# Mixture-of-experts trunk: experts of 129 to 192 tokens as one job with five matmul passes on each weight load, selections at the loop's head, and another order at the end of small jobs

## The chip, the cores and the metric

The kernel runs on one core of one Trainium2 chip. The metric is device time of one execution in microseconds (us). Before the change it is 1621.49 us, the median of three runs (1620.41 to 1622.36). The profile comes from one further execution, which took 1617.88 us; its span from the first to the last instruction is 1616.1 us.

## What is computed

Two residual layers over 256 tokens of width 1024. Each layer mixes (windowed attention beside a Fourier branch, one input and one output projection) and then applies a channel mixer. Layer 0 has a dense SwiGLU, layer 1 a mixture of eight experts, of which every token uses two:

```
logits = (t @ w_router)                      # 256 tokens, 8 experts
top_vals, top_idx = lax.top_k(logits, 2)
top_w = jax.nn.softmax(top_vals, axis=-1)
gates = sum(one_hot(top_idx, 8) * top_w[..., None], axis=1)
for e in range(8):
    out = out + gates[:, e:e+1] * (silu(t @ e_gate[e]) * (t @ e_up[e])) @ e_down[e]
```

The hidden width is 3584. All arrays are float32. The expert part holds most of the weights: 3 x 1024 x 3584 numbers, 44 MB, for each expert.

## The kernel before

**Precision.** TensorE multiplies in its fast fp32 format, so every number is split into a high part and a low remainder. A product of two split numbers takes three matmuls: high by high, high by low, low by high. ScalarE writes a weight's high part (`split_hi`, line 834), VectorE the remainder (`split_lo`, through line 1119).

**Granules.** Weights come in granules of 128 x 2048 numbers, 1 MB, by one DMA each on SyncE's queue (line 293). There are six raw slots (`RAW`) and three slots of split weights (`SPL`). ScalarE may split a granule only when TensorE has used the granule three before it (`w_used`); a DMA into a raw slot waits until VectorE has written the remainder of the granule six before (`slot_free`), and every sixth one also until TensorE has used that granule (`used_raw`), since one granule of six can be multiplied unsplit from its raw slot.

**Jobs.** The experts' tokens are packed into jobs of up to 128 tokens. A table that VectorE writes after the router tells each job's expert and its class; all engines loop over the jobs and branch on the class. An expert with more than 128 tokens gets a second job for the rest, after the eight first jobs; the second job is wide only if the expert has more than 192 tokens. Every job streams its expert's 42 granules: in this text g0 to g41 of a job. g0 and g1 are the gate weights of the first 512 hidden columns, g2 and g3 the up weights; then, six times, two gate granules of the next chunk, two down granules of this one, two up granules of the next; at last two down granules. So there are seven chunks.

**Wide jobs** (65 to 128 tokens, `swiglu`): three matmul passes on each 512-column block, 12 matmuls a granule, and four transposes a chunk (line 594). **Small jobs** (up to 64 tokens, `packed`): the high and low parts of 64 tokens fill the 128 stationary columns together, so a block needs two passes, 8 matmuls a granule. The pairs of rows are added while they are turned: `fold_T`, eight matmul records by a constant matrix, once for the gate and once for the up product. The SiLU (line 1037) follows the gate's fold, and VectorE's product `act_full` follows the up product's fold.

**Between jobs.** TensorE gathers the next job's tokens by a selection matrix (`gather`, two halves, 16 matmul records each); ScalarE and VectorE split them (`x_hi`, `x_lo`). It scatters a finished job's result in the next job behind g1 (`scatter_last`, after two copies on ScalarE), and VectorE adds it to x. VectorE makes the selections of the next job in the middle of the first three chunks: the way back (`select_slots`, line 1436), new slot numbers, the way in (`select_tokens`, line 1429). Each job begins with a one-number SiLU on ScalarE that has its table loaded (line 1088).

**Order at the places of the change.** Every engine runs its own list in order. In a small job ScalarE's list begins: y copies, split g2, gate copy, split g3, SiLU, split g4, split g5, and then for each chunk up copy, split g7, and so on. VectorE's: remainders g2, g3, two adds to x, remainder g4, two adds, remainder g5, first chunk. At the end ScalarE splits g41, copies the up product, splits the next job's g0, and only then splits the activation; VectorE likewise puts g41 and the next job's g0 ahead of the activation's remainder.

## Time and profile before

| What | Value |
|---|---|
| Median of three runs | 1621.49 us |
| Profiled execution | 1617.88 us |
| Its span | 1616.1 us, 20046 instructions |
| TensorE matmuls busy | 1504.2 us (93%), mean granted clock 0.975 |
| VectorE busy | 1149.1 us (71%) |
| ScalarE busy | 977.5 us (60%) |
| Read from memory | 466.94 MB, 290 GB/s over the span |

The jobs run from about 498 us to the end, so two thirds of the time are theirs. Busy time of matmuls counts each from its start to its modelled end, and consecutive ones overlap: their pace is the distance of their starts, not the busy mean. The granted clock is a share of 2.4 GHz; 0.5 is 1.2 GHz. In the trace `hT` is the job's split tokens, `actT` the split activation, `zs` the small jobs' scratch rows, `probs` the wide jobs' scratch, the selections and y; PEld is the weight load of TensorE.

### The profile page before, as it was taken

Reading aid. Unit: us, or ns where it says so; the run is one execution under the profiler, and the core shown is the slowest. Engines: PE = TensorE matmul, PEld = TensorE weight load, DVE = VectorE, ACT = ScalarE, POOL = GpSimd, SP = SyncE. Lnnn points to the kernel's source line nnn. Section 1 sums busy time; section 2 is a strip of 40 time slices with the busy share of each in tenths; the row PEclk is TensorE's granted clock in tenths of the full one; section 3 lists DMA queues with packets and bytes.
Section 4 is the critical chain, followed back from the end, with each engine's and each line's share of the span. In section 5 each row is a group of like instructions: output and inputs, shape, how many; then the busy total and the mean of one; then the engine's idle time right before and its main releaser. Section 6 shows DMA issues by size and latency. Waiting matters only on the chain.

```text
span 1616.1 us, 20046 instructions
## 1 busy us (share of the span) xinstructions
PE 1504.2 (93%) x6758; PEld 1170.7 (72%) x6759; DVE 1149.1 (71%) x931; ACT 977.5 (60%) x892; POOL 13.3 (1%) x26
## 2 busy tenths in 40 slices
PE   7979999989887998999999999999999999999998
PEld 5768888867665766767887887666667887666665
DVE  4655444445646877877887887787887987777877
ACT  3725333434524766677776776676676776667665
POOL 0010000000000000000000000000000000000000
PEclk9989999999788999999999999999999999999999
DMA  9265555543105999999998998999899998899896
GB/s 342 84 115 186 203 184 182 181 155 118 53 0 203 367 394 337 375 395 326 373 372 312 334 360 328 330 393 391 321 394 382 331 359 329 332 393 376 324 393 264
DMA packets 199521, 468.35 MB, mean 290 GB/s; under 512 B 7463, under 2 KB 9639, under 8 KB 199368
## 3 DMA queue, kind: packets, MB, share of 16 engines
q1 hardware_dynamic: 198368, 464.76, 78.1%
q0 software_dynamic: 1120, 3.25, 1.5%
q8 instruction: 16, 0.26, 0.1%
q14 instruction: 9, 0.07, 0.0%
q10 hardware_dynamic: 8, 0.00, 0.0%
HBM read 466.94 MB, written 1.05 MB: 290 GB/s over the span
## 4 chain that ended last, share of the span: by engine, by line
PE 65%; DMA 13%; DVE 10%; issue 6%; ACT 5%; SPq 0%; DVEq 0%; ACTq 0%
PE bank L426 63%; DMA raw<-in_e_up_dram 9%; DVE wlo L1119 6%; ACT whi L834 4%; DMA raw<-in_e_down_dram 4%; PE bank L594 1%; DVE xs L1119 1%; PE bank L447 1%; DVE hT L1119 1%; DMA raw<-in_w_in_dram 1%; DVE actT L1119 0%; DVE probs L1119 0%; PE bank L557 0%; ACT probs L919 0%; SPq L293 0%
## 5 line engine op out<-in xcount | busy, mean ns | idle before, releaser
L1119 DVE TENSOR_TENSOR wlo<-raw,whi 128x2048 fp32r<-128x2048 f32 x404 | 921.2, 2290 | 321.7 <-ACT whi L834 320.1
L834 ACT ACTIVATE whi<-raw 128x2048 fp32r<-128x2048 f32 x404 | 770.2, 1915 | 370.5 <-PE bank L426 245.8
L426 PE MATMUL bank<-whi,hT 128*128 128x512 f32 (+1 forms) x2112 | 740.0, 402 | 46.1 <-DVE wlo L1119 35.0
L426 PE MATMUL bank<-wlo,hT 128*128 128x512 f32 (+1 forms) x1392 | 548.3, 394 | 0.0
L426 PEld LDWEIGHTS bank<-whi,hT 128*128 128x128 f32 x2112 | 403.7, 192 | 152.9 <-DVE wlo L1119 61.5
L426 PEld LDWEIGHTS bank<-wlo,hT 128*128 128x128 f32 x1392 | 268.1, 193 | 51.7 <-issue 2.1
L426 PE MATMUL bank<-whi,actT 128*128 128x512 f32 x752 | 265.3, 407 | 17.6 <-DVE actT L1119 17.6
L426 PEld LDWEIGHTS bank<-whi,actT 128*128 128x128 f32 x752 | 141.8, 189 | 64.0 <-issue 23.5
L426 PE MATMUL bank<-wlo,actT 128*128 128x512 f32 x472 | 186.1, 394 | 0.0
L426 PE MATMUL bank<-raw,zs 128*128 128x512 f32 x288 | 129.4, 592 | 0.0
L426 PEld LDWEIGHTS bank<-wlo,actT 128*128 128x128 f32 x472 | 89.3, 189 | 23.2 <-issue 4.3
L426 PEld LDWEIGHTS bank<-cst,zs 128*128 128x128 f32 x704 | 95.2, 194 | 14.3 <-issue 7.7
L426 PE MATMUL bank<-cst,zs 128*128 128x64 f32 (+1 forms) x704 | 99.2, 285 | 0.0
L426 PEld LDWEIGHTS bank<-raw,zs 128*128 128x128 f32 x288 | 54.6, 189 | 54.7 <-issue 51.7
L952 ACT ACTIVATE actT<-bank 128x512 fp32r<-128x512 f32 x35 | 20.3, 598 | 58.1 <-PE bank L594 58.1
L1119 DVE TENSOR_TENSOR xs<-bank,xs 128x512 f32<-128x512 f32 x52 | 33.5, 683 | 21.9 <-PE bank L426 21.9
L426 PE MATMUL bank<-probs,hs 128*128 128x128 f32 x320 | 41.2, 285 | 3.7 <-DVE probs L1429 3.7
L426 PE MATMUL bank<-probs 128*128 128x512 f32 (+2 forms) x86 | 40.3, 610 | 3.5 <-DMA probs<-in_norm_mix_dram 2.2
L426 PEld LDWEIGHTS bank<-probs,hs 128*128 128x128 f32 x320 | 39.8, 200 | 4.5 <-DVE probs L1429 3.8
L447 PE MATMUL bank<-cst,hs 128*128 128x128 f32 x96 | 20.7, 402 | 22.4 <-DVE hs L1157 15.1
L965 ACT ACTIVATE probs<-bank 128x512 f32<-128x512 f32 x35 | 20.2, 598 | 35.2 <-PE bank L426 35.2
L447 PEld LDWEIGHTS bank<-cst,hs 128*128 128x128 f32 x96 | 17.9, 211 | 26.2 <-issue 25.5
(152 smaller groups left out, 605.9 us busy)
## 6 DMA issues: line engine op xcount, KB each, us to landing
raw<-in_e_gate_dram SPq DMA_DIRECT2D x128, 1024.0 KB, 9.2
raw<-in_e_up_dram SPq DMA_DIRECT2D x126, 1024.0 KB, 9.7
raw<-in_e_down_dram SPq DMA_DIRECT2D x126, 1024.0 KB, 7.1
raw<-in_ffn_gate_dram SPq DMA_DIRECT2D x14, 1024.0 KB, 5.1
raw<-in_ffn_up_dram SPq DMA_DIRECT2D x14, 1024.0 KB, 5.0
raw<-in_ffn_down_dram SPq DMA_DIRECT2D x14, 1024.0 KB, 4.8
raw<-in_w_in_dram SPq DMA_DIRECT2D x10, 1024.0 KB, 7.7
raw<-in_w_out_dram SPq DMA_DIRECT2D x8, 1024.0 KB, 7.3
```

The costliest lines, as they stand in the source:

```text
L426: return nc.tensor.matmul(o, a, b, start=start, stop=stop)
L447: m = nc.tensor.transpose(bank[k // 2][:, (k % 2) * SEQ + t * P:(k % 2) * SEQ + (t + 1) * P], hs[:, t, k * P:(k + 1) * P], ident)
L594: m = nc.tensor.transpose(bank[2 + t][:, b * P:(b + 1) * P], actg[:, t, b * P:(b + 1) * P], ident)
L834: nc.scalar.activation(whi[:, off % SPL, :], raw[:, off % RAW, :], ACT.Copy).then_inc(hi_ready, count)
L952: nc.scalar.activation(actThi[:, t].rearrange("p b s -> p (b s)"), bank[2 + t][:], ACT.Copy).then_inc(f.hi, 2 // tiles)
L965: nc.scalar.activation(actg[:, t, :], bank[t][:], ACT.Silu).then_inc(f.silu, 2 // tiles)
L1119: return nc.vector.tensor_tensor(o, a, b, op)
```

## The change

**One job for 129 to 192 tokens.** The table now has one job for each expert of up to 192 tokens and a third class, 2, for 129 to 192. Such a job (`tailed`) multiplies each granule three times for its first 128 tokens and twice for the 64 others, which lie packed as in a small job: 20 matmuls a granule. The tail has its own gather, folds, activation, result rows and scatter. Semaphores `tl_act`, `tl_dve` and `tl_pe` order it, and the two other classes raise them by a whole job's steps at their end (`no_tail`). An expert of more than 192 tokens still gets a second, small job.

**Selections.** The next job's way in, and the tail's, are made at the head of every job; VectorE's remainder of g2 follows them, ahead of the branch. The way back is made behind g5, ahead of the first chunk.

**Small jobs' order.** ScalarE splits g4 ahead of the SiLU. At the end the up copy stands ahead of g41's split, and the activation's parts and the next tokens ahead of the next job's g0 and g1.

**ScalarE's one-number SiLU** stands ahead of the job loop.

```diff
-NJ = 12
+NJ = 10
 HALFP = P // 2
+SLOTS = 2 * P
+FULL = P + HALFP
...
+TAIL_ACT, TAIL_DVE, TAIL_PE = 4 * JF + 3, 2 * JF + 7, 2 * JF + 5
...
+            def tailed(n, after_gate0, before_last, y_free, tokens):
+                base, n7 = n * JOBG + moe_base, n * JF
+                def main(w, half, to_bank, first=False):
+                    for b in range(4):
+                        k = 4 * half + b
+                        if first:
+                            tokens(k)
+                        mm3(bank[to_bank][:], xT[:, k, :, 0], xT[:, k, :, 1], *w[b], half == 0 and b == 0,
+                            half == 1 and b == 3)
+                def extra(w, half, to_bank):
+                    for b in range(4):
+                        k = 4 * half + b
+                        mm(bank[to_bank][:], xtailP[:, k, :], w[b][0], half == 0 and b == 0, False)
+                        m = mm(bank[to_bank][:], xtailP[:, k, :], w[b][1], False, half == 1 and b == 3)
+                    m.then_inc(w_used, 1)
+                def blocks(i):
+                    return [block_of((moe_base + i) % SPL, b) for b in range(4)]
+                def proj(g, i, half, to_bank):
+                    pe.wait_ge(lo_ready, g + 1)
+                    main(blocks(i), half, to_bank)
+                    extra(blocks(i), half, to_bank + 1)
+                def fold_T(rows_, to_bank):
+                    for b in range(4):
+                        m = mm(bank[to_bank][:, b * HALFP:(b + 1) * HALFP], rows_[:, b * P:(b + 1) * P], fold, True, True)
+                    m.then_inc(tl_pe, 1)
+                def gate_T(j):
+                    pe.wait_ge(tl_act, n * TAIL_ACT + 4 * j + 2)
+                    fold_T(gcopy, 1)
+                def up_T(j):
+                    pe.wait_ge(tl_act, n * TAIL_ACT + 4 * j + 4)
+                    fold_T(ucopy, 3)
+                def down2(j, g, i, half, first, last):
+                    pe.wait_ge(lo_ready, g + 1)
+                    pe.wait_ge(mo.lo, (n7 + j) * 2 + 2)
+                    w = blocks(i)
+                    for kk in range(2):
+                        for c in range(2):
+                            b = 2 * half + kk
+                            mm3(bank[4 + c][:], actThi[:, 0, b, :], actTlo[:, 0, b, :], *w[2 * kk + c],
+                                first and half == 0 and kk == 0, last and half == 1 and kk == 1)
+                    pe.wait_ge(tl_dve, n * TAIL_DVE + 2 * j + 5)
+                    for kk in range(2):
+                        for c in range(2):
+                            b = 2 * half + kk
+                            mm(bank[6 + c][:], atailK[:, b, :], w[2 * kk + c][0], first and half == 0 and kk == 0, False)
+                            m = mm(bank[6 + c][:], atailK[:, b, :], w[2 * kk + c][1], False, last and half == 1 and kk == 1)
+                    m.then_inc(w_used, 1)
+                pe.wait_ge(lo_ready, base + 1)
+                main(blocks(0), 0, 0, True)
+                pe.wait_ge(tl_dve, n * TAIL_DVE + 1)
+                for k in range(KD):
+                    for t in range(TT):
+                        m = mm(bank[3][:, k * HALFP:(k + 1) * HALFP], hs[:, t, k * P:(k + 1) * P], selGT[:, t, :],
+                               t == 0, t == TT - 1)
+                m.then_inc(tl_pe, 1)
+                pe.wait_ge(lo_ready, base + 2)
+                main(blocks(1), 1, 0, True)
+                pe.wait_ge(tl_dve, n * TAIL_DVE + 2)
+                extra(blocks(0), 0, 1)
+                extra(blocks(1), 1, 1)
+                after_gate0()
+                proj(base + 2, 2, 0, 2)
+                gate_T(0)
+                proj(base + 3, 3, 1, 2)
+                def body(j, first):
+                    g = base + 4 + j * 6
+                    pe.wait_ge(mo.silu, (n7 + j + 1) * 2)
+                    pe.wait_ge(tl_act, n * TAIL_ACT + 4 * j + 3)
+                    proj(g, 4, 0, 0)
+                    act_T(mo, 1, n7 + j)
+                    up_T(j)
+                    proj(g + 1, 5, 1, 0)
+                    if first:
+                        y_free()
+                    down2(j, g + 2, 6, 0, first, False)
+                    down2(j, g + 3, 7, 1, False, False)
+                    proj(g + 4, 8, 0, 2)
+                    gate_T(j + 1)
+                    proj(g + 5, 9, 1, 2)
+                body(0, True)
+                with pe.Fori(1, JF - 1) as j:
+                    body(j, False)
+                j = JF - 1
+                before_last(0)
+                act_T(mo, 1, n7 + j)
+                up_T(j)
+                pe.wait_ge(tl_act, n * TAIL_ACT + 4 * j + 3)
+                before_last(1)
+                for half in range(2):
+                    down2(j, base + JOBG - 2 + half, JOBG - 2 + half, half, False, True)
+                pe.wait_ge(xlo_s, (n + 1) * 2 + 2)
+                pe.wait_ge(tl_act, n * TAIL_ACT + TAIL_ACT)
+                scatter(selST, ytail, 0, tl_pe)
+                pe.wait_ge(tl_dve, n * TAIL_DVE + TAIL_DVE)
...
                 gate_copy(0, base + 2)
                 sp_(3)
+                sp_(4)
                 silu(0)
-                sp_(4)
                 sp_(5)
...
                 silu(j + 1)
+                up_copy(JF - 1, base + JOBG - 2)
                 sp_(11, j)
-                up_copy(JF - 1, base + JOBG - 2)
+                act_hi(JF - 1, 0)
+                before_last(0)
+                before_last(1)
+                sp_(JOBG - 12, 2)
+                sp_(JOBG - 11, 2)
+            def tailed(n, lap0, start, before_last):
+                base, n7 = n * JOBG + moe_base, n * JF
+                def sp_(i, extra=0, count=1):
+                    split_hi(base + i + extra * 6, moe_base + i, lap0 + i // RAW + extra, count)
+                def up_rows(j):
+                    act.wait_ge(w_used, base + 4 + j * 6)
+                    copy(ucopy, bank[3][:], tl_act)
+                def gates(j, granules):
+                    act.wait_ge(w_used, granules)
+                    nc.scalar.activation(actg[:, 0, :], bank[0][:], ACT.Silu).then_inc(mo.silu, 2)
+                    copy(gcopy, bank[1][:], tl_act)
+                def silu_tail(j):
+                    act.wait_ge(tl_pe, n * TAIL_PE + 2 * j + 2)
+                    nc.scalar.activation(sgT.rearrange("p b s -> p (b s)"), bank[1][:, 0:256], ACT.Silu).then_inc(tl_act, 1)
+                def hi_tail(j):
+                    act.wait_ge(tl_dve, n * TAIL_DVE + 2 * j + 4)
+                    nc.scalar.activation(atailP[:, :, 0, :], actf[:, :, 0:HALFP], ACT.Copy).then_inc(tl_act, 1)
+                start()
+                sp_(2)
+                act.wait_ge(tl_pe, n * TAIL_PE + 1)
+                nc.scalar.activation(xtail[:, :, :, 0], bank[3][:].rearrange("p (k s) -> p k s", k=KD),
+                                     ACT.Copy).then_inc(tl_act, 1)
+                gates(0, base + 2)
+                sp_(3)
+                silu_tail(0)
+                sp_(4)
+                sp_(5)
+                with act.Fori(0, JF - 1) as j:
+                    up_rows(j)
+                    sp_(6, j)
+                    actT_hi(mo, 1, n7 + j)
+                    sp_(7, j)
+                    hi_tail(j)
+                    gates(j + 1, base + j * 6 + 6)
+                    sp_(8, j)
+                    sp_(9, j)
+                    sp_(10, j)
+                    silu_tail(j + 1)
+                    sp_(11, j)
+                j = JF - 1
+                up_rows(j)
                 sp_(JOBG - 12, 2)
                 before_last(0)
-                act_hi(JF - 1, 0)
+                actT_hi(mo, 1, n7 + j)
                 before_last(1)
+                hi_tail(j)
                 sp_(JOBG - 11, 2)
+                act.wait_ge(w_used, base + JOBG)
+                for c in range(2):
+                    copy(ytail[:, c * 512:(c + 1) * 512], bank[6 + c][:], tl_act)
...
+            nc.scalar.activation(warm, eps, ACT.Silu)
             with act.Fori(0, njobs) as n:
-                wide = read_wide(act, n)
-                nc.scalar.activation(warm, eps, ACT.Silu)
+                kind = read_class(act, n)
...
                 sp_(5)
-                chunk(0)
-                for i, m in enumerate(middle):
-                    chunk(i + 1, m)
-                with dve.Fori(1 + len(middle), JF - 1) as j:
+                way_back()
+                with dve.Fori(0, JF - 2) as j:
                     chunk(j)
-                act_full(JF - 1)
+                j = JF - 2
+                act_full(j)
+                sp_(7, j, 2)
+                act_lo(j, 2)
+                for i in (8, 9, 10):
+                    sp_(i, j)
+                act_full(j + 1)
+                act_lo(j + 1, 0)
+                sp_(11, j)
+                before_last(0)
+                before_last(1)
+                sp_(12, j)
+                sp_(13, j)
+            def tailed(n, start, way_back, before_last):
+                base, n7 = n * JOBG + moe_base, n * JF
+                def sp_(i, extra=0):
+                    split_lo(base + i + extra * 6, moe_base + i)
+                def product_tail(j):
+                    dve.wait_ge(tl_act, n * TAIL_ACT + 4 * j + 3)
+                    dve.wait_ge(tl_pe, n * TAIL_PE + 2 * j + 3)
+                    tt(actf[:, :, 0:HALFP], bank[3][:, 0:256].rearrange("p (b s) -> p b s", b=4), sgT,
+                       ALU.mult).then_inc(tl_dve, 1)
+                def lo_tail(j):
+                    dve.wait_ge(tl_act, n * TAIL_ACT + 4 * j + 5)
+                    tt(atailP[:, :, 1, :], actf[:, :, 0:HALFP], atailP[:, :, 0, :].bitcast(F32),
+                       ALU.subtract).then_inc(tl_dve, 1)
+                def chunk(j):
+                    act_mul(mo, 1, n7 + j, base + j * 6 + 4)
+                    sp_(6, j)
+                    actT_lo(mo, 1, n7 + j)
+                    product_tail(j)
+                    sp_(7, j)
+                    lo_tail(j)
+                    for i in (8, 9, 10, 11):
+                        sp_(i, j)
+                dve.wait_ge(tl_act, n * TAIL_ACT + 1)
+                tt(xtail[:, :, :, 1], bank[3][:].rearrange("p (k s) -> p k s", k=KD), xtail[:, :, :, 0].bitcast(F32),
+                   ALU.subtract).then_inc(tl_dve, 1)
+                sp_(3)
+                start(0)
+                sp_(4)
+                start(1)
+                sp_(5)
+                way_back()
+                select_slots(selST, tmpT2, sidx[:, 2:3], tl_dve, link)
+                with dve.Fori(0, JF - 1) as j:
+                    chunk(j)
+                j = JF - 1
+                act_mul(mo, 1, n7 + j, base + JOBG - 2)
                 sp_(JOBG - 6, 1)
                 before_last(0)
-                act_lo(JF - 1, 0)
+                actT_lo(mo, 1, n7 + j)
+                product_tail(j)
                 before_last(1)
+                lo_tail(j)
                 sp_(JOBG - 5, 1)
+                for t in range(TT):
+                    for c in range(2):
+                        dve.wait_ge(tl_pe, n * TAIL_PE + 2 * JF + 2 * t + c + 2)
+                        add_x(2 * t + c, t, c, tl_dve)
...
+                def way_back(idx, more=1):
+                    select_slots(selS, tmpS, idx, gst_s, lambda m: link(m, more))
                 def x_next(half):
                     x_lo(n + 1, half)
+                def no_tail():
+                    dve.sem_inc(tl_dve, TAIL_DVE - 1)
+                steps[0] = start_steps
+                link(nc.vector.tensor_scalar(iota, iota, float(SLOTS), None, ALU.add))
+                select_tokens(selGT, tmpT, iota[:, 0:HALFP], tl_dve, link, gslotT, HALFP)
+                select_tokens(selG, tmpS, iota, sel_s, link)
+                if_steps = steps[0]
+                split_lo(n * JOBG + moe_base + 2, moe_base + 2)
...
+                nc.vector.tensor_scalar(sidx, sidx, float(SLOTS), None, ALU.add)
...
+    c[:, C_FIRST:C_FIRST + NE] = e * SLOTS
+    c[:, C_MORE:C_MORE + NE] = (NE - e) * SLOTS - FULL
```

In this cut the old last lines of `packed` stand as context in the new `tailed`, since both end alike. The branches on the class are left out.

## Rows read from the trace of the kernel before

**Rows 1.** The page's chain of work that ended last, shares of the span by engine.

```profile
PE 65%; DMA 13%; DVE 10%; issue 6%; ACT 5%; SPq 0%; DVEq 0%; ACTq 0%
```

**Rows 2.** One line's instructions: count, ns min/median/max, first and last start, form.

```profile
L1037 ACT ACTIVATE zs<-bank x42: 361/366/388, 513.5 to 1594.8; 128x256 f32<-128x256 f32 x42
L952 ACT ACTIVATE actT<-bank x35: 593/598/601, 148.6 to 1359.4; 128x512 fp32r<-128x512 f32 x35
```

**Rows 3.** Timeline: start, duration, engine, line; ScalarE's table load at four jobs' heads.

```profile
1119.05 1.28 ACT L1088 ACT_TABLE_LOAD   x1
1238.43 1.28 ACT L1088 ACT_TABLE_LOAD   x1
1367.05 1.28 ACT L1088 ACT_TABLE_LOAD   x1
1488.10 1.28 ACT L1088 ACT_TABLE_LOAD   x1
```

**Rows 4.** Stretches: us; PE, PEld, DVE, ACT, POOL busy; granted clock, DMA share, GB/s.

```profile
905.68:922.85 17.17, 17.17 (x78) 14.21 (x77) 15.71 (x12) 12.48 (x8) 0.00 (x0) 1.00 0.98 366
1164.75:1180.73 15.98, 15.18 (x67) 10.98 (x66) 13.04 (x10) 11.13 (x11) 0.00 (x0) 1.00 1.04 394
1132.00:1137.00 5.00, 2.70 (x7) 2.10 (x8) 5.00 (x4) 2.21 (x2) 0.00 (x0) 0.76 0.50 153
1142.00:1146.50 4.50, 4.50 (x17) 2.87 (x16) 3.81 (x4) 3.42 (x3) 0.00 (x0) 1.00 0.27 49
```

**Rows 5.** Timeline of the head of the small job that begins at 1119.

```profile
1128.27 1.28 DVE L1119 TENSOR_TENSOR xs<-bank,xs 128x512 f32<-128x512 f32 x2
1129.74 0.39 ACT L1037 ACTIVATE zs<-bank 128x256 f32<-128x256 f32 x1 [3.71 <-PE bank L426]
1130.02 3.70 ACT L834 ACTIVATE whi<-raw 128x2048 fp32r<-128x2048 f32 x2
1131.96 2.29 DVE L1119 TENSOR_TENSOR wlo<-raw,whi 128x2048 fp32r<-128x2048 f32 x1 [2.41 <-ACT whi L834]
1134.30 0.60 PE L426 MATMUL bank<-whi,hT 128*128 128x512 f32 x1 [2.70 <-DVE wlo L1119]
1134.53 3.76 SPq L293 DMA_DIRECT2D raw<-in_e_gate_dram  x2
1137.69 1.14 PE L426 MATMUL bank<-cst,zs 128*128 128x64 f32 x8
1140.56 3.60 PE L426 MATMUL bank<-raw,zs 128*128 128x512 f32 x8
1144.47 1.07 SPq L293 DMA_DIRECT2D raw<-in_e_down_dram  x2
```

**Rows 6.** Timeline of the end of the small job before it.

```profile
1111.63 2.29 DVE L1119 TENSOR_TENSOR wlo<-raw,whi 128x2048 fp32r<-128x2048 f32 x1
1115.00 0.47 PE L426 MATMUL bank<-whi,actT 128*128 128x512 f32 x1 [2.25 <-DVE actT L1119]
```

**Rows 7.** Timeline of the kernel's last scatter, which has nothing beside it.

```profile
1608.53 3.69 PE L426 MATMUL bank<-probs 128*128 128x512 f32 x8 [1.25 <-ACT probs L867]
1612.26 0.69 DVE L1119 TENSOR_TENSOR xs<-bank,xs 128x512 f32<-128x512 f32 x1 [0.17 <-PE bank L426]
```

**Rows 8.** Groups of VectorE's selections: busy us, mean ns, idle before.

```profile
L1436 DVE SCALAR_TENSOR_TENSOR probs<-probs,small 128x256 f32<-128x256 f32 x18 | 7.9, 478 | 0.0
L1429 DVE SCALAR_TENSOR_TENSOR probs<-probs,small 128x128 f32<-128x128 f32 x20 | 6.1, 348 | 0.4
```

**Rows 9.** Timeline of a wide job's first chunk: VectorE's product, then the transposes.

```profile
887.73 0.68 DVE L1119 TENSOR_TENSOR probs<-bank,probs 128x512 f32<-128x512 f32 x1
888.47 0.66 PE L594 MATMUL bank<-cst,probs 128*128 128x128 f32 x4 [0.44 <-DVE probs L1119]
```

**Rows 10.** TensorE's first matmul of the first job, and the instruction queue of the page.

```profile
500.79 0.79 PE L426 MATMUL bank<-whi,hT 128*128 128x512 f32 x1 [4.55 <-issue]
q8 instruction: 16, 0.26, 0.1%
```

157 lines of the change are left out of this document (85 added, 72 removed).

## Prediction

> **What bounds the kernel now.** I read the page's chain first [rows 1]: TensorE holds 65% of it and the DMAs 13%. So no one engine is the answer, and the stages have to be taken apart. The second view is the count of two lines that only one class of job runs [rows 2]. The small jobs' SiLU ran 42 times, seven times a job: six small jobs. The copy behind the transposes ran 35 times; the dense layer has 2 x 7 of them, so 21 are left: three wide jobs. Nine jobs for eight experts means that exactly one expert has more than 128 tokens. The last job ran the small code (its SiLU stands at 1594.8, while the last wide copy is at 1359.4), and by the old table a second job is small only if its expert has at most 192 tokens. So the change will merge one wide and one small job, and eight jobs are left: five small, two wide, one tailed.
>
> The third view gives each class its pace. From table load to table load [rows 3] the small job at 1119.05 took 119.4 us and the wide one at 1238.43 128.6; the small one at 1367.05, behind a wide job, 121.1. A wide chunk takes 17.17 us with TensorE busy throughout at clock 1.00, and the DMA at 366 GB/s [rows 4]: 72 matmuls and four transposes (some 0.4 us) give (17.17 - 0.4) / 72 = 0.233 us from matmul to matmul. A small chunk takes 15.98 us at DMA share 1.04 and 394 GB/s: six granules in 15.98 us, 2.66 each, is the memory's pace, and seven such chunks are 111.9 us. The other 7.5 us of a small job are at its borders. The timeline there shows where: in 1132 to 1137 the DMA share is 0.50, in 1142 to 1146.5 it is 0.27 [rows 4]. That is 2.5 + 3.3 = 5.8 us in which the memory idles.
>
> **The merged job.** It removes one small job of a run of small ones: -119.4 us (121.1 by the other row of its kind). The wide job of the same expert grows by these steps, all on TensorE, which a wide job keeps busy already:
> - Eight more matmuls in each granule. Head (g0 to g3): 32 x 0.233 = 7.5. Six bodies of six granules: 48 x 0.233 = 11.2 each, 67.1. Last two granules: 16 x 0.233 = 3.7.
> - Folds: fourteen, eight records each. One took 1.14 us in a stretch at clock 0.76 [rows 4, 5]; at full clock that is 0.85, 11.9 in all.
> - The tail's gather, 32 records of 64 columns like a fold's: four folds, 3.5.
> - At the end nothing lies beside the tail's scatter. The kernel's last scatter shows that case [rows 7]: 1.25 us wait for the copies, the scatter, and the last add to 1612.95; from 1607.28 that is 5.7 us.
>
> Sum 99.4 us. What is added elsewhere has cover. A body lasts 6 x 20 x 0.233 + 0.4 + 1.7 = 30.1 us. In it VectorE has six remainders of 2.29 [rows 5] and four small operations, some 16 us, ScalarE six splits of 1.85 and six small ones, some 14, the memory 6 x 2.66 = 16. Their waits have room too: behind the product's fold lies a granule of 4.7 us and the main part of the next (2.8) before the tail's activation is needed, and ahead of that VectorE has 0.7 + 0.4 + 2.29 + 0.4 to do. If one wait a chunk is late after all, it costs like the one at 1134.30 [rows 5], 2.7 us and the clock after it. I take none. The merge is then worth -119.4 + 99.4 = -20.0 (between -23, with the other row and shorter folds, and -10, with a 1.4 us wait in each chunk).
>
> **The head of a small job.** Here ScalarE stood idle for 3.71 us until the gate's fold let it run the SiLU at 1129.74, and only then split g4 (at 1130.02) [rows 5]. So VectorE's remainder of g4 came at 1131.96 and TensorE got it at 1134.30 after 2.70 us idle. The clock had fallen by then (0.76 over this stretch [rows 4]): g4's eight matmuls went on to 1137.69, 3.4 us where 8 x 0.233 = 1.9. Now g4 is split in the idle 3.71, by 1127.9. Late next is VectorE: the adds to x end at 1129.55, g4's remainder at 1131.85, two more adds (1.28) and g5's remainder (2.29) at 1135.4, the way back, which now stands here, (0.48 + 0.48 + 0.4) at 1136.8, the product at 1137.2. TensorE, done with g3 at 1131.60, starts g4 at 1131.9, folds, waits for g5 at 1135.4 and reaches g6 at 1137.3, where it came at 1140.56: 3.3 us earlier. That is what the memory waits for. SyncE issued g10 at 1134.53, when g4's remainder freed its slot, and g12 at 1144.47, when TensorE had used g6 raw. Both come earlier by about this much, so the idle 5.8 us shrink by 3.3.
>
> Ahead of that the head gains and loses on the same instant. ScalarE's table load (1.28) and one-number SiLU are gone [rows 3]; VectorE gets the selections before g2's remainder, one update, two pairs of half width, two pairs of 0.35 and 0.28 [rows 8], overlapped some 2 us. I cost the pair at nothing: TensorE scatters between g1 and g2, 3.7 us by the row of the last one [rows 7]. Without that cover it is +2 us a small job. Five heads: -16.5 (ends: 0, if the memory makes up what it lost in the later chunks anyway, and -29, if all 5.8 us go).
>
> **The end of a small job.** TensorE idled 2.25 us at 1115.00 for the activation's remainder, which stood behind the next job's g0 (1111.63 to 1113.92) [rows 6]. Now it is free at about 1112.7. But g41's remainder now stands behind it, then the two token remainders, and the next job's g0 is whole only at about 1118.2 instead of 1113.9. TensorE ends the job near 1116.7 instead of 1118.7 and then waits: 0.5 us is left of the 2.2. Behind the last job nothing waits, so it keeps some 2.1. Four borders and the end: -4.1. The later slots could instead starve SyncE's queue by what they are late beyond the queue's depth, up to 1.5 us a border: +6 is the other side, -11 if all of the 2.25 us stay.
>
> **Wide jobs.** There the way back falls on a wait. In the first chunk TensorE waited 0.44 us at 888.47 for VectorE's product at 887.73 [rows 9], and VectorE had worked without a gap before it. The 1.35 us go in front of that product: +2.7 for two wide jobs (0 to 2.9).
>
> **Code run for the first time.** TensorE's first matmul of the first job came 4.55 us late with nothing to wait for but issue, behind the branch over the wide code [rows 10]. The tailed job's first branch jumps likewise, with TensorE's list some 2 us ahead by then: +3 (0 to 9, if two more branches do it). The Trainium skill, Runtime: NRT & Kernel Launch, section Instruction fetch mechanics, says that a taken branch out of what is loaded must fetch before it goes on; the trace agrees, with this 4.55 us. It also puts 2048 instructions into TensorE's memory. What that would do to every lap is a rival below.
>
> **Sum.** -20.0 - 16.5 - 4.1 + 2.7 + 3 = -34.9 us. The profiled execution took 1617.88 us, so 1583.0; its median neighbour is 1621.49, 3.6 above it, and by that I predict 1621.5 - 34.9 = 1586.6, say 1587.
>
> **Rivals.**
> - The small jobs keep their time (the memory's pace decides, and the borders' idle is only moved to a later chunk). For it: 394 GB/s in a steady chunk [rows 4]. Against: an idle queue has nothing to catch up with at share 1.04. Time 1621.5 - 20.0 + 2.7 + 3 = 1607. Chance 0.17.
> - The tailed job waits once a chunk, for a list that I took as covered. Price as at 1134.30, 2.7 and 1.5 for the clock: 7 x 4.2 = 29, 1616. Against it the 14 and 16 us of work in 30. Chance 0.06.
> - TensorE's code no longer stays loaded. Place: the jobs' loop. Wide and small code together hold about 500 matmuls with as many weight loads, the tailed code adds about as many again. Price 4.55 us [rows 10] for each exposed fetch. For it: that row. Against: instruction fetches were 16 packets in the whole run [rows 10], so nine laps over the old code cost none each. One exposed fetch in each of seven further laps gives 1587 + 32 = 1619, chance 0.06; it turns slower than before from eight on, and two in each of eight laps, less the 3 counted already, give 1587 + 70 = 1657, chance 0.04. By the Trainium skill's figure (the same section) the loop, near 2100 instructions by this count, would no longer fit, where the old 1100 did.
> - The expert has over 192 tokens: then its second job stays and the tail comes on top, 1621.5 + 99.4 - 20.6 + 5.7 = 1706. Against: the last job's class [rows 2]. Chance 0.01.
>
> **How the numbers follow.** 0.66 is left for the forecast, whose own range is 1574 to 1600: terms at their ends, not all together. Below it lie shorter borders than I count (down to -29 and -11), above it the first rival. Range 1571 to 1609, with some 0.1 above and little below. A measurement tells this kernel from no change at about 0.2%, 3.2 us. Faster holds the forecast, the first rival, and most of the second and third: 0.92. Slower: 0.05, same: 0.03.
>
> **What would show it.** Eight jobs: the small SiLU 35 times, the copy behind the transposes 35 times as before, no table load in the loop. Tailed chunks 30.1 us apart at clock 1.00 with TensorE busy throughout; 33 or more would be the second rival. In small jobs TensorE's gap ahead of g4 down from 2.70 us to some 0.3, with full clock behind it, and g12's DMA some 3 us earlier against the job's head; a small job of 119 us would be the first rival. In wide jobs a gap of about 1.8 us before the first transposes. Issue gaps of several us at each job's head on TensorE, and more than some 25 packets on the instruction queue, would be the third. I am wrong if the merge alone is not worth 10 to 23 us or if the small jobs do not get shorter.

## The result and the profile after

The changed kernel takes 1603.67 us (median of four runs, 1597.59 to 1611.11) where the kernel before, measured along with it, takes 1620.95 (1618.01 to 1622.36). The ratio is 0.9898, 95% interval 0.9853 to 0.9943: 17.3 us less, where 34.9 were predicted. The time lies inside the predicted range, but only half of the gain came.

The profiled execution took 1611.11 us, its span is 1609.3. First the structure, from the page and from one line's instructions (count, ns min/median/max, first and last start, form):

```profile
HBM read 422.90 MB, written 1.05 MB: 263 GB/s over the span
PE 67%; DMA 11%; DVE 11%; issue 5%; ACT 5%; SPq 0%; DVEq 0%; ACTq 0%
L1174 ACT ACTIVATE zs<-bank x35: 358/364/387, 526.2 to 1589.9; 128x256 f32<-128x256 f32 x35
L1089 ACT ACTIVATE actT<-bank x35: 593/597/599, 156.5 to 1478.8; 128x512 fp32r<-128x512 f32 x35
```

The small SiLU now runs 35 times instead of 42, the copy behind the transposes 35 times as before [rows 2], and 44 MB less is read than the 466.94 MB before: eight jobs, as read from the counts; which one is tailed, the matmul counts below show. The chain's shares hardly moved [rows 1]; a chain over the whole span can't show what went wrong here.

Now job by job. A job is cut where ScalarE reads the next job's class. Columns as in [rows 4]. First the kernel before, jobs of the classes small, small, wide, wide, small, small, wide, small, small (the first, second, fourth and last of the nine; the sum is over all nine):

```profile
497.20:620.00 122.80, 110.94 (x483) 81.14 (x484) 90.86 (x65) 80.96 (x70) 0.00 (x0) 0.97 0.95 356
620.00:739.60 119.60, 110.84 (x489) 80.87 (x489) 92.32 (x65) 82.48 (x71) 0.00 (x0) 0.99 0.98 368
868.50:998.10 129.60, 127.77 (x574) 104.53 (x573) 109.14 (x71) 90.86 (x63) 0.00 (x0) 1.00 0.92 340
1486.60:1616.10 129.50, 116.05 (x503) 83.29 (x501) 97.35 (x70) 84.94 (x73) 0.00 (x0) 0.99 0.86 326
sum 1118.90, PE 1055.34 PEld 803.32 DVE 884.88 ACT 768.42 POOL 0.00; mean PE 117.26 PEld 89.26 DVE 98.32 ACT 85.38 POOL 0.00
```

The changed kernel's jobs are small, small, wide, tailed, small, small, wide, small:

```profile
505.60:629.00 123.40, 110.95 (x482) 79.96 (x483) 89.20 (x67) 80.62 (x70) 0.00 (x0) 0.96 0.93 350
629.00:743.90 114.90, 110.30 (x489) 79.58 (x488) 93.09 (x70) 80.90 (x69) 0.00 (x0) 1.00 1.02 379
743.90:877.60 133.70, 128.99 (x571) 105.17 (x570) 113.00 (x78) 89.96 (x62) 0.00 (x0) 0.99 0.94 349
877.60:1105.40 227.80, 224.05 (x1061) 185.88 (x1059) 121.28 (x94) 102.75 (x92) 0.00 (x0) 0.99 0.53 194
1105.40:1238.00 132.60, 114.49 (x490) 81.82 (x491) 90.92 (x71) 79.59 (x69) 0.00 (x0) 0.94 0.83 312
1238.00:1353.10 115.10, 110.52 (x490) 79.61 (x489) 93.19 (x71) 80.99 (x70) 0.00 (x0) 1.00 1.02 383
1353.10:1485.20 132.10, 127.39 (x571) 104.06 (x570) 113.00 (x77) 89.90 (x61) 0.00 (x0) 1.00 0.95 353
1485.20:1609.30 124.10, 115.61 (x505) 82.49 (x504) 97.87 (x75) 83.33 (x71) 0.00 (x0) 1.00 0.88 330
sum 1103.70, PE 1042.30 PEld 798.57 DVE 811.56 ACT 688.05 POOL 0.00; mean PE 130.29 PEld 99.82 DVE 101.44 ACT 86.01 POOL 0.00
```

The jobs' part fell from 1118.9 to 1103.7 us. Small jobs behind small ones fell from 119.6 to 115.0, and the tailed job took 227.8 (predicted 128.6 + 99.4 = 228.0). Two rows stand out. The first small job did not gain: 123.4 beside 122.8. And the small job behind the tailed one took 132.6, 17.6 more than its like, with a clock of 0.94 and DMA share 0.83. TensorE's rows at these two places, and the two stretches from 1110, say what kind of time it is:

```profile
514.29 0.79 PE L442 MATMUL bank<-whi,hT 128*128 128x512 f32 x1 [9.71 <-issue]
1124.06 0.79 PE L442 MATMUL bank<-whi,hT 128*128 128x512 f32 x1 [14.47 <-issue]
1110.00:1124.00 14.00, 0.00 (x0) 0.00 (x0) 4.74 (x12) 0.00 (x0) 0.00 (x0) 0.57 0.03 6
1124.00:1132.00 8.00, 7.94 (x21) 5.69 (x22) 0.00 (x0) 1.61 (x2) 0.00 (x0) 0.68 0.32 113
```

TensorE waits for "issue" only: nothing that another engine or a transfer owes. For 14 us no matmul runs and the memory stands still as well; behind it the granted clock is 0.68 for 8 us, a mix of 2.4 and 1.2 GHz. The 4.55 us of [rows 10] are the same kind of row. The DMA view of 1110 to 1126 (GB/s in 40 slices of 0.4 us) and the page's line of the instruction queue show what goes on:

```profile
GB/s 0 0 0 41 0 0 0 0 0 0 0 82 0 0 0 0 0 0 0 0 0 0 41 0 0 0 41 0 0 0 0 0 0 0 0 41 0 0 0 0
q8 instruction: 6, 0.10, 3.2%
q8 instruction: 28, 0.46, 0.1%
```

All that moves there are six packets of instructions, 16 KB each (0.46 MB by 28). TensorE's branch records in the trace stand at 1110.36, 1113.83, 1119.41 and 1123.58, and a fetch follows each of them: out of the tailed code to the loop's end, back to the loop's head, over the wide code to the next branch, and over the tailed code to the small one. The first three ways take 3.5, 5.6 and 4.2 us from record to record; their branch records alone last 3.31, 4.68 and 4.12 us (the second way also reads the class, 0.9 us), the fourth 0.23. Of the 65 branch records in the jobs' loop only these three and two at the first job (6.05 and 4.94 us) last more than 0.3 us; half of all last 0.21 or less. The whole run now has 28 such packets instead of 16 [rows 10]. What had been the third rival happened, though at two places and not in every lap.

### The profile page after: what moved, and what is told of

The parts are those of the page before. It is cut to its first block, busy times and chain, and to the rows that moved or that the text cites. A ratio compares the mean times of both kernels' runs of the same rounds, so it can differ in the third digit from the quotient of the medians.

```text
span 1609.3 us, 19717 instructions
## 1 busy us (share of the span) xinstructions
PE 1499.3 (93%) x6758; PEld 1172.8 (73%) x6759; DVE 1075.8 (67%) x920; ACT 897.4 (56%) x839; POOL 13.3 (1%) x26
## 4 chain that ended last, share of the span: by engine, by line
PE 67%; DMA 11%; DVE 11%; issue 5%; ACT 5%; SPq 0%; DVEq 0%; ACTq 0%
PE bank L442 65%; DMA raw<-in_e_gate_dram 8%; DVE wlo L1325 7%; ACT whi L971 4%; DMA raw<-in_e_down_dram 3%; DVE xs L1325 1%; PE bank L610 1%; PE bank L463 1%; DMA raw<-in_w_in_dram 1%; DVE hT L1325 1%; DVE probs L1325 0%; SPq L309 0%; DVE actT L1325 0%; PE bank L573 0%; ACT probs L1056 0%
## 5 line engine op out<-in xcount | busy, mean ns | idle before, releaser
L1325 DVE TENSOR_TENSOR wlo<-raw,whi 128x2048 fp32r<-128x2048 f32 x368 | 840.0, 2290 | 365.3 <-ACT whi L971 363.6
L971 ACT ACTIVATE whi<-raw 128x2048 fp32r<-128x2048 f32 x368 | 700.9, 1914 | 319.1 <-PE bank L442 212.8
L442 PE MATMUL bank<-whi,hT 128*128 128x512 f32 (+1 forms) x2112 | 736.7, 401 | 51.2 <-issue 24.2
L442 PE MATMUL bank<-wlo,actT 128*128 128x512 f32 x496 | 194.5, 392 | 0.0
L442 PEld LDWEIGHTS bank<-wlo,actT 128*128 128x128 f32 x496 | 93.2, 188 | 20.9 <-issue 2.2
L442 PE MATMUL bank<-raw,zs 128*128 128x512 f32 x240 | 107.9, 592 | 0.0
L442 PEld LDWEIGHTS bank<-raw,zs 128*128 128x128 f32 x240 | 45.5, 190 | 45.6 <-issue 43.1
L1164 ACT ACTIVATE zs<-bank 128x512 f32<-128x512 f32 x35 | 20.5, 585 | 40.7 <-PE bank L442 40.6
L1004 ACT ACTIVATE zs<-bank 128x512 f32<-128x512 f32 (+1 forms) x34 | 17.8, 558 | 43.5 <-PE bank L442 43.5
L463 PE MATMUL bank<-cst,hs 128*128 128x128 f32 x96 | 21.2, 405 | 22.0 <-DVE hs L1363 12.7
L442 PE MATMUL bank<-probs,hs 128*128 128x128 f32 x288 | 37.2, 285 | 3.8 <-DVE probs L1629 3.8
L442 PEld LDWEIGHTS bank<-probs,hs 128*128 128x128 f32 x288 | 35.9, 201 | 4.5 <-DVE probs L1629 3.9
```

The lines of the kernel that those rows point to most:

```text
L442: return nc.tensor.matmul(o, a, b, start=start, stop=stop)
L463: m = nc.tensor.transpose(bank[k // 2][:, (k % 2) * SEQ + t * P:(k % 2) * SEQ + (t + 1) * P], hs[:, t, k * P:(k + 1) * P], ident)
L971: nc.scalar.activation(whi[:, off % SPL, :], raw[:, off % RAW, :], ACT.Copy).then_inc(hi_ready, count)
L1004: return nc.scalar.activation(o, i, ACT.Copy).then_inc(s, 1)
L1164: nc.scalar.activation(gcopy, bank[0][:], ACT.Copy).then_inc(mo.silu, 1)
L1325: return nc.vector.tensor_tensor(o, a, b, op)
```

## The experiments

Two theories stood against each other. **Code**: the loop's code is too long to stay loaded. **Wait**: jumps cost this at all times, but TensorE's sequencer is usually ahead of its matmuls and hides them; behind the tailed job it is not, since it waits for VectorE's last adds (to 1110.3) before it may branch.

### Each chunk's code held once

The three classes write 18 of a job's 42 granules out (four, the first chunk's six, the loop's six, two). Here the first chunk runs in the loop, with a branch where it differs. Counted from the kernels, with a matmul as two instructions and register instructions left out, TensorE's loop had some 930 instructions before, has 1850 in the changed kernel, and 1390 here (the 2140 and 1620 of the expectation are another, higher count).

```diff
-                body(0, True)
-                with pe.Fori(1, JF - 1) as j:
-                    body(j, False)
+                with pe.Fori(0, JF - 1) as j:
+                    body(j, None)
...
-                    if first:
-                        y_free()
-                    down2(j, g + 2, 6, 0, first, False)
+                    with pe.If(j == 0):
+                        y_free()
+                        down2(j, g + 2, 6, 0, True, False)
+                    with pe.Else():
+                        down2(j, g + 2, 6, 0, False, False)
```

> The changed kernel, but TensorE's code of each class holds its chunk once instead of twice (the first chunk's different down granule stands behind a branch on j == 0). By count this takes about 500 instructions out of the job loop, 2140 to about 1620. Code theory (TensorE's code does not all stay loaded, so three branches behind the tailed job wait for it): the gap of 14.47 us behind the tailed job falls below 3 us (the tail's wait for its adds), and no more than 2 fetches fall near it; the first job's 9.71 us stays, since its two jumps stay forward jumps into code not yet run (5 to 10). Time some 13 to 17 us under the changed kernel's. Wait theory (TensorE's queue waits there for something that the change brought, the tail's adds or the selections at the head): both gaps stay within 1 us, time as the changed kernel's.

Measured: 1584.35 us (1583.18 to 1585.55), ratio 0.9794 (0.9759 to 0.9828), 19 us less than the changed kernel. TensorE's two rows, and the job behind the tailed one with the sum over the jobs:

```profile
505.18 0.79 PE L442 MATMUL bank<-whi,hT 128*128 128x512 f32 x1 [6.14 <-issue]
1100.83 0.49 PE L442 MATMUL bank<-whi,hT 128*128 128x512 f32 x1 [3.12 <-DVE probsT L1642]
1093.50:1212.40 118.90, 112.20 (x490) 80.21 (x491) 90.97 (x71) 79.77 (x69) 0.00 (x0) 1.00 0.93 347
sum 1083.60, PE 1037.75 PEld 796.04 DVE 811.27 ACT 687.97 POOL 0.00; mean PE 129.72 PEld 99.51 DVE 101.41 ACT 86.00 POOL 0.00
```

The tail's last wait is still in this kernel, and every chunk has more branches than before; yet the 14.47 us are 3.12, and the job takes 118.9 instead of 132.6. The same three branch records behind the tailed job now last 0.40, 0.23 and 0.21 us instead of 3.31, 4.68 and 4.12. The first job gets back 3.6 of its gap and takes 118.6; there the expectation missed, which had this gap stay: one long branch record, of 7.05 us, is left of the two. Packets on the instruction queue: 21. Code is confirmed, Wait explains at most the 3.12 that are left.

### The small job's code first

```diff
-                with pe.If(kind == 1):
-                    swiglu(...)
+                with pe.If(kind == 0):
+                    packed(...)
```

> The changed kernel, but on TensorE the small jobs' code stands first behind the loop's head, then wide, then tailed; nothing else differs, the other engines keep their order. Code theory: the first job runs straight into its code, so its gap falls from 9.71 us to under 4; the way from the end of the tailed code back to the head is one jump, so 14.47 falls to 4 to 7. Wait theory: both gaps stay.

Measured: 1600.67 us (1597.15 to 1605.93), ratio 0.990 (0.9868 to 0.9932), the time of the changed kernel. The rows at the heads of jobs 0, 1, 3, 4 and 5:

```profile
510.64 0.50 PE L442 MATMUL bank<-whi,hT 128*128 128x512 f32 x1 [0.83 <-DVE wlo L1325]
618.67 0.79 PE L442 MATMUL bank<-whi,hT 128*128 128x512 f32 x1 [5.72 <-issue]
869.55 0.79 PE L442 MATMUL bank<-whi,hT 128*128 128x512 f32 x1 [2.66 <-issue]
1105.21 0.79 PE L442 MATMUL bank<-whi,hT 128*128 128x512 f32 x1 [5.68 <-issue]
1228.15 0.79 PE L442 MATMUL bank<-whi,hT 128*128 128x512 f32 x1 [7.13 <-issue]
```

The first job's gap is gone and the one behind the tailed job is 5.68 instead of 14.47, but jobs 1, 3 and 5 have gaps that the changed kernel does not have and the expectation did not name. With 35 packets, more is fetched than ever. The order decides where the fetches stand, and hardly what they cost in sum: the issue gaps add up to 21.2 us here and to 24.2 in the changed kernel. It also speaks against Wait: a small job behind a small one has no tail to wait for, and still pays 5.72 and 7.13 us.

### A long stretch of code that never runs

The kernel before, with 530 matmuls between wide and small code under a class that no job has.

```diff
+                    with pe.If(wide == 2):
+                        for i in range(530):
+                            mm(bank[0][:], xP[:, i % KD, 0:P], whi[:, 0, 0:512], True, True)
+                    with pe.Else():
                         packed(...)
```

> The kernel before, with 530 matmuls that never run put on TensorE between the wide and the small code, behind a second branch: about as many instructions as the tailed job has. Code theory: the first job's gap of 4.55 us becomes 8 to 10 (two jumps instead of one), the rest of the run is as before, within 3 us a job, since code that never runs pushes nothing out by itself; time +4 to +8 us. Wait theory (the longer gap of the first job belongs to the selections and the new waits): 4.55 stays within 0.5, time within 2 us of before.

Measured: 1623.11 us (1619.06 to 1627.45), ratio 1.0022 (0.9996 to 1.0048). The interval holds 1, so the time does not show the step; the rows do. The first job's gap is the only issue gap of more than 1 us in the jobs' loop:

```profile
508.91 0.79 PE L426 MATMUL bank<-whi,hT 128*128 128x512 f32 x1 [10.02 <-issue]
```

So the first job's extra 5.2 us (9.71 less 4.55) belong to the second jump over code that isn't loaded (its branch records last 6.26 and 5.11 us); what is skipped need not be run for that. And later laps pay nothing for 1060 instructions that merely stand between: here code that is not run pushed nothing out. In the changed kernel the long branches come only after the tailed job has run through its own code.

### The old head of a small job

```diff
+                sp_(4)
                 silu(0)
-                sp_(4)
```

(Read from the experiment to the changed kernel: g4's split stands behind the SiLU again.)

> The changed kernel, but ScalarE splits g4 behind the SiLU again, as before. If the step is worth what the prediction says, the gap ahead of g4 is 2.7 us again in every small job, half clock follows it, and each of the five small jobs is 3 to 4 us longer (a small job behind a small one 118 to 119 us instead of 115.0): +15 to +20 us on the changed kernel. Rival (the 115 us come from the new end of the small jobs and the table load that is gone): under +5 us in all.

Measured: 1620.04 us (1614.59 to 1622.7), ratio 1.0001 (0.9979 to 1.0022): 16.4 us more than the changed kernel. TensorE's row ahead of g4 in the small job at 1242 is the one of [rows 5] again:

```profile
1260.30 0.50 PE L442 MATMUL bank<-whi,hT 128*128 128x512 f32 x1 [2.70 <-DVE wlo L1325]
```

In the changed kernel that row has a gap of 0.19 us:

```profile
1253.51 0.50 PE L442 MATMUL bank<-whi,hT 128*128 128x512 f32 x1 [0.19 <-DVE wlo L1325]
```

A small job takes 118.3 here and 115.0 in the changed kernel, 3.3 us as worked out, and g12's DMA stands 3.4 us later against the job's head (1270.46 from 1242.34, beside 1262.79 from 1238.03). The step holds.

### The old end of a small job

```diff
-                up_copy(JF - 1, base + JOBG - 2)
                 sp_(11, j)
-                act_hi(JF - 1, 0)
+                up_copy(JF - 1, base + JOBG - 2)
+                sp_(JOBG - 12, 2)
                 before_last(0)
+                act_hi(JF - 1, 0)
                 before_last(1)
-                sp_(JOBG - 12, 2)
                 sp_(JOBG - 11, 2)
```

VectorE's list goes back in the same way.

> The changed kernel with the old order at the end of small jobs on ScalarE and VectorE: the up copy, the activation's parts and the next tokens go back behind g41's split and the next job's g0. Step as predicted (-4.1 us for four borders and the end): TensorE's 2.25 us ahead of the last products returns and its 1.37 us at the next job's first matmuls goes, so a small job behind a small one takes 115.9 instead of 115.0 us, and the kernel about 4 us more than the changed one, 1608 beside 1603.7 (ratio to the kernel before 0.992 instead of 0.990). Rival, the memory's pace decides at the borders: it makes up the wait in the next chunk, the job stays at 115.0 and the time at 1604.

Measured: 1610.22 us (1602.38 to 1617.97), ratio 0.9925 (0.9904 to 0.9946). The jobs' part of the profile is 1108.5 us, 4.8 more than the changed kernel's. TensorE waits ahead of the last products as in [rows 6]:

```profile
736.89 0.47 PE L442 MATMUL bank<-whi,actT 128*128 128x512 f32 x1 [2.26 <-DVE actT L1325]
```

A small job behind a small one takes 116.0 (1.0 more), the last one 126.1 (2.1 more), the first one 125.7 and the one behind the tailed job 136.3 (2.4 and 3.7 more, some tenths of it by other issue gaps), a wide one behind a small one 130.3 (1.8 less than 132.1, as the 1.4 us wait at its first matmuls is gone). That is near the expected 4 us, by the same terms; the memory does not make the wait up. The medians differ by 6.6 us, but the two intervals overlap, so the rows and the jobs' parts carry this.

### The wide way back in the middle of the first chunk

```diff
-                    way_back()
-                with dve.Fori(0, JF - 1) as j:
+                    chunk(0, way_back)
+                with dve.Fori(1 if way_back else 0, JF - 1) as j:
```

> The changed kernel, but a wide job makes its way back in the middle of its first chunk, where the kernel before had it, instead of ahead of that chunk's product. Step as predicted (+1.35 us for each of two wide jobs): the gap before the first transposes falls from 1.95 to 0.44 us, a wide job from 132.2 to 130.7 us, and the kernel by 3.0 us, 1601 beside 1603.7. Rival, the wait is made up by what comes behind it in the job: the gap falls, the job stays at 132 us and the time within 1 us. Both expect TensorE's issue gaps of about 9.7 us in the first job and 14.5 us behind the tailed one as in the changed kernel.

Measured: 1595.71 us (1592.95 to 1599.96), ratio 0.9856 (0.983 to 0.9882). The row before the first transposes of a wide job, first in the changed kernel, then here:

```profile
766.46 0.66 PE L610 MATMUL bank<-cst,probs 128*128 128x128 f32 x4 [1.95 <-DVE probs L1325]
```

```profile
751.78 0.44 PE L610 MATMUL bank<-cst,probs 128*128 128x128 f32 x2 [0.45 <-DVE probs L1325]
```

Both wide jobs take 130.7 us, 1.5 less than the 132.1 to 132.3 that a wide job takes elsewhere. The medians differ by 8 us, the jobs' parts by 5.0 (1098.7 beside 1103.7): of these, 3.0 are the two gaps and 1.5 the lower clock of one wide job in the changed kernel's profile (133.7 us at 0.99). The rest is spread of what runs ahead of the jobs (last section).

### Short code, small first, wide way back

The first, second and last of these edits together.

> Each chunk's code held once on TensorE, the small job's code first behind the loop's head, and the wide way back in the middle of the first chunk. Code theory (TensorE fetches code anew because wide, tailed and small code together are more than stays loaded, and the small code held first cost laps only through that): with the shorter code the order costs no lap anything, no issue gap over 1 us in any job from the second on; the first job's 6.14 us gap falls to about 0.8 (-5.3) and the wide jobs lose 1.5 each (-3.0): 1584.4 - 8.3 = 1576. Rival, the jump back over the longer code costs a fetch wherever it stands: gaps of 5 to 7 us at the heads of jobs 1, 4 and 5 as with the small code first alone (5.72, 5.68, 7.13), which gives 1576 + 18 = 1594.

Measured: 1581.39 us (1577.08 to 1585.01), ratio 0.9755 (0.973 to 0.978). The rows at the heads of jobs 0, 1, 3 and 4:

```profile
510.71 0.50 PE L442 MATMUL bank<-whi,hT 128*128 128x512 f32 x1 [0.83 <-DVE wlo L1338]
617.66 0.79 PE L442 MATMUL bank<-whi,hT 128*128 128x512 f32 x1 [5.89 <-issue]
867.55 0.50 PE L442 MATMUL bank<-whi,hT 128*128 128x512 f32 x1 [2.89 <-issue]
1098.56 0.79 PE L442 MATMUL bank<-whi,hT 128*128 128x512 f32 x1 [2.53 <-issue]
```

The expectation missed: job 0 takes 111.7 us instead of 118.6, but job 1 takes 121.8 instead of 114.9, the same 6.9 us, and a gap of 2.89 us stands at the tailed job's head. From job 5 on there is none, so the rival (every lap) is wrong too. Some 6 us are paid once in either order, and the small code first adds the 2.9. The branch records say where: 6.17 us out of the small code to the loop's end at the end of job 0, which no lap had run before, and 5.03 us to the same place behind the first wide job, although jobs 0 and 1 had run it by then. So the loop's length alone does not decide what stays loaded.

### The tail's last wait behind the branches

```diff
-                pe.wait_ge(tl_dve, n * TAIL_DVE + TAIL_DVE)
...
                 def job_split(k):
+                    if k == 0:
+                        pe.wait_ge(tl_dve, n * TAIL_DVE + 1)
```

VectorE raises `tl_dve` once ahead of the loop, so that each wait counts one more. Added to the run before:

> As the run before it, and TensorE's wait for the tailed job's last adds moved out of the tailed code to the next job's first tokens, behind the branches. Code and branch theory: TensorE's sequencer reads the class and branches during the scatter, so that of the 3.12 us gap behind the tailed job only the adds' 0.7 us and the signal are left, about 1 us: -2 us, 1574, and the job behind the tailed one 116.8 instead of 118.8 us. Rival, the gap is the adds themselves or VectorE's selections, which the trace names as its end: it stays near 3 us and the time at that of the run before it.

Measured: 1584.38 us (1579.63 to 1590.04), ratio 0.9781 (0.9754 to 0.9807). The job behind the tailed one takes 116.6 us with a gap of 0.86, as expected, and the jobs' part is 1079.8 instead of 1082.7. The median did not follow: 3 us more instead of 2 less than the run before, within the spread of both.

The same edit alone in the changed kernel parts the two theories once more:

> The changed kernel with nothing but TensorE's wait for the tailed job's last adds moved out of the tailed code to the next job's first tokens, behind the branches; the code keeps its length. Code theory: the sequencer reaches its first jump some 3 us earlier (during the scatter instead of at the adds' end), and the three jumps take their 13 us as before, so the issue gap behind the tailed job falls from 14.47 to 10 or 11.5 us and the job by as much, 132.6 to about 129: 1600 beside 1603.7. Wait theory (the jumps would be hidden if the sequencer could only run ahead): the gap falls below 3 us, the job to 119, the kernel to 1590.

Measured: 1600.94 us (1596.92 to 1607.35), ratio 0.988 (0.9852 to 0.9907).

```profile
1113.72 0.79 PE L442 MATMUL bank<-whi,hT 128*128 128x512 f32 x1 [10.05 <-issue]
```

The sequencer now branches at 1099.99, while the scatter's matmuls still run, and its next branches stand at 1103.41, 1109.27 and 1113.15: 3.4, 5.9 and 3.9 us, 13.2 in all as before. Only the head start of 4 us is gained (the job takes 128.6 us). Wait is refuted as the cause, and is worth 4 us beside long code and 2 to 3 beside short (119.6 to 116.6, and 118.9 to 116.5 in the next run).

### The best of them

Short code in the changed kernel's order, the wide way back, and the wait behind the branches.

> Each chunk's code held once on TensorE, the wide way back in the middle of the first chunk, and the wait for the tailed job's last adds behind the branches; the code of the classes stands in the order of the changed kernel (wide, tailed, small). By the runs before it, job by job: first job 118.6 as with the shorter code alone, small ones 114.9, wide ones 130.7, tailed 227.8, the one behind it 116.6: 2 us less than with the small code first, since that order only moved the first job's 6 us to the second (5.9 to 6.0) and put 2.7 to 2.9 ahead of the tailed job: 1080 to 1583, as the spread of the time ahead of the jobs allows, with the jobs' part at 1078.5 us. Rival, the order is worth something: the first job's gap costs more than the second's saved, and the jobs' part stays at 1080 or over.

Measured: 1575.38 us (1570.78 to 1583.72), ratio 0.9727 (0.9697 to 0.9757): 45.7 us less than the 1621.05 of the kernel before, measured beside it, and the lowest median of all. Its first job, its tailed job, the one behind it and its sum:

```profile
492.40:610.90 118.50, 110.31 (x482) 80.11 (x483) 89.05 (x67) 80.51 (x70) 0.00 (x0) 0.97 0.96 360
856.70:1083.00 226.30, 222.56 (x1061) 184.78 (x1060) 121.31 (x94) 102.78 (x92) 0.00 (x0) 1.00 0.54 196
1083.00:1199.50 116.50, 112.05 (x490) 80.19 (x491) 90.93 (x71) 79.75 (x69) 0.00 (x0) 1.00 0.94 354
sum 1076.70, PE 1036.15 PEld 794.92 DVE 810.99 ACT 688.36 POOL 0.00; mean PE 129.52 PEld 99.37 DVE 101.37 ACT 86.05 POOL 0.00
```

The sum is 1.8 us under the expected 1078.5, most of it in the tailed job (226.3 for 227.8); the median is below the expected times ("1080 to 1583", where 1080 can only stand for 1580). The rival is wrong: the sum stays under 1080.

## Why the prediction was wrong

**What failed: "Code run for the first time".** That term was +3 us (0 to 9). It measured 9.71 - 4.55 = 5.2 at the first job, and 132.6 - 118.9 = 13.7 behind the tailed one (11.4 of gap, the rest at the lower clock behind it): 18.9 us, 16 more than counted. I placed the cost at the tailed job's first branch, where the trace shows no issue gap (the two branch records there last 0.21 and 0.07 us, so that code was loaded already), and took the way back out of that code for free. The mechanism stood in the text as the third rival, "TensorE's code no longer stays loaded", at 0.10, priced at one or two fetches in each lap. In fact the laps between small and wide jobs cost nothing, and the one lap behind the tailed job costs three jumps at 3.5 to 5.6 us. The evidence against it, 16 packets in nine laps, was evidence on the old code.

The Trainium skill, Runtime: NRT & Kernel Launch, section Instruction fetch mechanics, says that code is refilled in blocks of 16 KiB, 256 instructions each; the trace agrees on the size, with 28 packets of 16 KB. It puts 2048 instructions into TensorE's memory. These runs do not decide on that figure: by my count of 1850 without register instructions the changed loop lies close under it, by the 2140 in the expectation of the first experiment over it. What they show is that the loop's length alone does not tell: the changed loop fetched anew behind the tailed job, later laps over 1990 listed instructions, 1060 of them never run, did not, and the loop of 1390 with the small code first did so behind the first wide job.

**The other steps, against the runs.**
- Merge, -20.0: the tailed job took 227.8 for 228.0, with tailed chunks 29.87 us apart at clock 1.00 for 30.1. -119.4 + 227.8 - 128.6 = -20.2. The second rival (a wait in each chunk) is excluded by that row:

```profile
965.56:995.43 29.87, 29.87 (x142) 24.99 (x141) 15.81 (x10) 14.00 (x13) 0.00 (x0) 1.00 0.58 210
```

- What the sum left out: the sequencer's way from the tail's last add to the next matmul, 118.9 - 116.5 = 2.4 us even with short code.
- Heads, -16.5: -16.4 by the medians, -16.5 by the jobs' parts (1120.2 beside 1103.7). In the small job at 1238, g4's wait fell from 2.70 us [rows 5] to 0.19, and its matmuls run at full clock. The first rival (small jobs keep their time) falls with it.
- Ends, -4.1: -4.8 by the jobs' parts. The 2.25 us of [rows 6] are gone, and a new wait of 1.4 us stands at the next job's first matmuls, since g0's remainder is late; both were named, and their place is right:

```profile
1240.99 0.49 PE L442 MATMUL bank<-whi,hT 128*128 128x512 f32 x1 [1.37 <-DVE wlo L1325]
```

- Wide jobs, +2.7: +3.0, the gap of [rows 9] grew from 0.44 to 1.95 us.
- Sum with the measured terms: -20.2 + 2.4 - 16.5 - 4.8 + 3.0 + 18.9 = -17.2 us, beside -17.3 by the medians. That it comes so close is partly luck: by the jobs' parts of the two profiles the difference is 15.2 us, 2.0 less than the sum, of which the slower wide job (133.7 us) explains 1.5. Without the code's 18.9 the steps give -36.1, where the prediction without its +3 has -37.9, and the run with short code, in which 1.6 us of the first job's longer gap are left, shows it: 1584.35 is 34.5 under the 1618.82 of the kernel before beside it.

In the two profiled executions the difference is only 6.8 us (1617.88 and 1611.11), since the jobs of the changed kernel began 8.4 us later, through a stage that was not edited (below).

## What to carry to other kernels

A branch that adds a class of job adds code to the loop: ask not only whether the new code is loaded when it is first entered, but what it pushes out, and look at the first matmul behind it for a gap with "issue" as its releaser and at the packets of the instruction queue. Writing a loop's first pass as a branch inside the loop, instead of a copy ahead of it, gave back 19 us here, nearly all of the 20 that the merged job saves. A wait at the very end of a job's code can cost more than its length, as the engine can't run ahead over the jumps behind it: the last add took 0.69 us here, and moving the wait was worth 2.4 to 4 us. Put it where its data is first used.

## What the hardware showed beyond that

- One jump to code that is not loaded cost 3.3 to 7.3 us by TensorE's branch records (5.92 for the one behind the 4.55 us of [rows 10]), where a branch to loaded code lasted 0.07 to 0.42; several in a row simply add up. While TensorE stands, nothing else goes on for long: the splits wait for it to release their slots, and the memory moved 6 GB/s in the 14 us from 1110.
- With the small code first in the long loop, job 1's gap is the same first jump to the loop's end (5.98 us, as 6.17 with short code); the jump back to the head behind it lasted 0.24. Later that loop paid on the way back too: 3.34 us behind the tailed job and 7.32 ahead of job 5. Which blocks a fetch pushes out I did not settle; no run here tells it.
- Ahead of the jobs, in a stage with the same code in both kernels, TensorE ran at a granted clock of 0.55 from 60 to 67 us in the changed kernel's profile and at 1.00 in the one before, the level of 1.2 GHz for most of it beside 2.4. From 55 to 60 us its matmuls were busy for 4.09 us in both, at 1.00, so what it had just done does not tell the two apart. First the changed kernel, then the one before:

```profile
60.00:67.00 7.00, 7.00 (x23) 5.75 (x22) 5.01 (x7) 3.33 (x3) 0.00 (x0) 0.55 0.40 139
```

```profile
60.00:67.00 7.00, 7.00 (x49) 6.24 (x48) 6.55 (x11) 4.47 (x9) 0.00 (x0) 1.00 0.33 124
```

  Over the profiled executions of all kernels the jobs began at 492.4 to 505.6 us, as wide a spread as that of the changed kernel's four times. So effects of a few microseconds were read from the jobs' parts and not from the total time.
